# Routing of a mixture of experts: one-hot products in f32r on the full array, expert biases in two f32r parts, top four found in the dense stage, first gather issued in the routing stage

**Profiler page.** How to read it: one execution, slowest core, us unless ns; L and a number is a source line. 1 busy time by engine, 2 the same in 40 slices (tenths; PEclk the granted TensorE clock), 3 DMA queues, 4 the chain that set the end, 5 groups by cost and what they waited for, 6 DMA issues and landing times. The chain is left out here.

```text
span 2820.5 us, 40435 instructions
## 1 busy us (share of the span) xinstructions
PE 2594.1 (92%) x13520; PEld 2084.8 (74%) x13521; DVE 1812.0 (64%) x2583; ACT 1489.3 (53%) x1956; POOL 322.0 (11%) x324
## 2 busy tenths in 40 slices
PE   6999899995989989679999999999999999999993
PEld 5888644434878668377978888789889888988882
DVE  3231377755330432677888887887888697788884
ACT  4111355443321432356676776776776676767774
POOL 0000023320000000211111021112111111211110
PEclk9999799986999999589999999999999999999997
DMA  4111000002520032278898898988898898889894
GB/s 157 60 45 45 1 0 1 1 1 84 185 88 32 1 107 98 65 265 280 255 296 272 294 312 255 315 291 260 275 335 255 253 310 261 247 272 340 279 334 166
DMA packets 362309, 521.31 MB, mean 185 GB/s; under 512 B 13569, under 2 KB 306433, under 8 KB 362210
## 3 DMA queue, kind: packets, MB, share of 16 engines
q1 hardware_dynamic: 351058, 481.36, 51.5%
q0 software_dynamic: 11184, 39.07, 5.8%
HBM read 483.29 MB, written 37.10 MB: 184 GB/s over the span
## 5 line engine op out<-in xcount | busy, mean ns | idle before, releaser
L1519 ACT CAST first_w_hi<-w_raw 128x2048 fp32r<-128x2048 f32 x256 | 518.7, 2049 | 51.0 <-PE ps L1920 51.0
L1882 PE MATMUL ps<-e_x_parts,first_w_hi 128*128 128x320 f32 x1824 | 475.4, 347 | 0.0
L1882 PEld LDWEIGHTS ps<-e_x_parts,first_w_hi 128*128 128x128 f32 x1824 | 343.6, 188 | 0.2
L1525 DVE TENSOR_TENSOR e_more_lo<-w_raw,first_w_hi 128x2048 fp32r<-128x2048 f32 x130 | 297.0, 2285 | 0.0
L1525 DVE TENSOR_TENSOR e_more_lo<-e_more_raw,e_more_hi 128x2048 fp32r<-128x2048 f32 x129 | 294.4, 2283 | 1.3 <-ACT e_more_hi L1519 1.3
L1525 DVE TENSOR_TENSOR first_w_lo<-w_raw,first_w_hi 128x2048 fp32r<-128x2048 f32 x128 | 292.5, 2286 | 0.0
L1880 PE MATMUL ps<-e_x_parts,first_w_lo 128*128 128x160 f32 x1216 | 290.7, 239 | 1.2 <-DVE e_x_parts L1550 1.2
L1880 PE MATMUL ps<-e_x_parts,e_more_lo 128*128 128x160 f32 x1216 | 288.1, 237 | 0.0
L1519 ACT CAST e_more_hi<-e_more_raw 128x2048 fp32r<-128x2048 f32 x130 | 255.1, 1972 | 61.4 <-PE ps L1920 53.4
L1880 PEld LDWEIGHTS ps<-e_x_parts,first_w_lo 128*128 128x128 f32 x1216 | 233.5, 192 | 1.6 <-issue 1.6
L1880 PEld LDWEIGHTS ps<-e_x_parts,e_more_lo 128*128 128x128 f32 x1216 | 232.1, 191 | 0.0
(11 more groups left out here) (335 smaller groups left out, 5724.0 us busy)
## 6 DMA issues: line engine op xcount, KB each, us to landing
w_raw<-in_w_gate_up_dram SPq DMA_DIRECT2D x196, 1024.0 KB, 5.9
e_more_raw<-in_w_gate_up_dram SPq DMA_DIRECT2D x66, 1024.0 KB, 5.3
w_raw<-in_w_down_dram SPq DMA_DIRECT2D x64, 1024.0 KB, 6.0
e_more_raw<-in_w_down_dram SPq DMA_DIRECT2D x64, 1024.0 KB, 7.2
w_raw<-in_w_in_dram SPq DMA_DIRECT2D x12, 1024.0 KB, 5.2
w_raw<-in_w_xkv_dram SPq DMA_DIRECT2D x8, 1024.0 KB, 5.5
mix_y<-in_x_dram SPq DMA_DIRECT2D x8, 512.0 KB, 4.4
w_raw<-in_w_out_dram SPq DMA_DIRECT2D x4, 1024.0 KB, 5.0
```

The source lines that it names most:

```text
L1519: nc.scalar.copy(dst, src).then_inc(hi_done, 1)
L1525: nc.vector.tensor_tensor(dst, src, hi.bitcast(f32), ALU.subtract).then_inc(lo_done, 1)
L1882: last = nc.tensor.matmul(bank, w_hi[s][:, tile], xp[:, kk, :], start=False, stop=(kk == KT - 1), skip_group_check=True)
```

**Starting point.**

| what | value |
|---|---|
| median of 3 runs | 2815.39 us (2814.98 to 2823.26) |
| the profiled execution | 2822.29 us, span 2820.5 us |
| mean granted TensorE clock | 0.943 |
| busy share of the span | PE 92%, PEld 74%, DVE 64%, ACT 53%, POOL 11% |

**Computes.**

```python
def moe_ffn(h, w_router, b_router, w_gate_up, b_gate_up, w_down, b_down):
    logits = (h @ w_router).astype(jnp.float32) + b_router.astype(jnp.float32)   # 1024 x 32
    top_val, top_idx = lax.top_k(logits, TOP_K)                                  # TOP_K = 4
    gates = jax.nn.softmax(top_val, axis=-1).astype(h.dtype)
    ...   # tokens sorted by expert, cut into blocks: row_tok, row_gate, block_e
    def expert_block(args):
        xe, e = args
        gu = xe @ w_gate_up[e] + b_gate_up[e]
        g = jnp.minimum(gu[:, 0::2], SWIGLU_LIMIT)
        up = jnp.clip(gu[:, 1::2], -SWIGLU_LIMIT, SWIGLU_LIMIT)
        glu = g * jax.nn.sigmoid(g * SWIGLU_ALPHA)
        return ((up + 1.0) * glu) @ w_down[e] + b_down[e]

    yb = lax.map(expert_block, (xb, block_e)).reshape(n_rows, d)
    return jnp.zeros_like(h).at[row_tok].add(yb * row_gate[:, None])
```

**Patch.** In the dense stage VectorE adds the bias and finds the top eight of a token tile as soon as its logits are there (the logits of two tiles lie in two PSUM banks in turn). In the routing stage all operands of the one-hot products are f32r, the gate as two parts (so three columns of `worth` an item, not two), and the second of the two products of a pair takes 128 weight columns, not 32. The count products come ahead of the transposes of the biases, the running sum over tiles is one scan, the fields of the item table come ahead of the slots, and the four products by `pos` are one. The biases are f32r in a high and a low part where they were bf16 in three; GpSimd has no part in it, and 64 zero rows fill the array. GpSimd issues the gathers of item 0 in the routing stage, once each row table is written. In the expert stage the low parts of units 0 and 1 are made where they were ready before, and item 0's row parts come ahead of units 1 to 4. Buffers `fold`, `xg` and `y` are merged or moved. The core of the diff:

```diff
+                def pick(t):
+
+                    if t == 0:
+                        dve.wait_ge(r_in, 64)
+                    dve.wait_ge(logit_done, t + 1)
+                    nc.vector.tensor_tensor(logits[:, t, :], ps[:, 6 + t % 2, 0:NE], br[:, :], ALU.add
+                                            ).then_inc(picked, 1)
+                    dve.wait_ge(picked, 3 * t + 1)
+                    nc.vector.max(k.best[:, t, :], logits[:, t, :]).then_inc(picked, 1)
+                    dve.wait_ge(picked, 3 * t + 2)
+                    nc.vector.max_index(k.besti[:, t, :], k.best[:, t, :], logits[:, t, :]).then_inc(picked, 1)
...
-                            last = nc.tensor.matmul(ps[:, 6, (t - 2) * NE:(t - 1) * NE], ht[:, (t - 2) % 2, kk, :],
+                            last = nc.tensor.matmul(ps[:, 6 + t % 2, 0:NE], ht[:, (t - 2) % 2, kk, :],
...
+                V.tensor_tensor(some_member[:, 0], hot[:, :, 0, :], hot[:, :, 1, :], ALU.add)
+                step(V.tensor_tensor(some_member[:, 1], hot[:, :, 2, :], hot[:, :, 3, :], ALU.add))
+                step(V.tensor_tensor(member[:, :, :], some_member[:, 0], some_member[:, 1], ALU.add))
+                dve.wait_ge(made, 8)
+                V.tensor_copy(ones[:, :], one_row[:, :])
+                step(V.tensor_scalar(not_before[:, :], tri_made[:, :], 0.0, None, ALU.min), "member")
...
+                step(V.tensor_copy(gate_hi[:, :], k.gates[:, :, :].rearrange(flat)))
+                step(V.tensor_tensor(gate_lo[:, :], k.gates[:, :, :].rearrange(flat), gate_hi[:, :].bitcast(f32),
+                                     ALU.subtract))
+
+                dve.wait_ge(mm_done, 1)
+                total = ps[:, 1, 0:TT * NE]
+                step(V.tensor_tensor_scan(base[:, :, :].rearrange("p e t -> p (e t)"),
+                                          keep_sum[:, :, :].rearrange("p e t -> p (e t)"), total, 0.0, ALU.mult, ALU.add))
+                counts = base[:, :, TT - 1]
...
+                step(V.tensor_tensor(pos[:, :, :], before, base[:, :, :].rearrange("p e t -> p t e"), ALU.add))
+                step(V.tensor_tensor(pick[:, :, :, :], hot[:, :, :, :], bc(pos[:, :, :], (P, TT, TOPK, NE), 2), ALU.mult))
...
-                    V.tensor_tensor(in_off[:, q4, :], bc(count_row[:, :], wide, 1), bc(off4, wide, 2), ALU.is_equal)
+                    V.tensor_tensor(in_off[:, q4, :], bc(count_row[:, :], wide, 1), bc(off[:, q4], wide, 2), ALU.is_equal)
                     step(V.tensor_tensor(in_item[:, q4, :], bc(count_row[:, 0:ITEMS], narrow, 1),
-                                         bc(item4, narrow, 2), ALU.is_equal))
-                    V.tensor_tensor(worth[:, q4, 0, :], in_item[:, q4, :], bc(tok4, narrow, 2), ALU.mult)
-                    step(V.tensor_tensor(worth[:, q4, 1, :], in_item[:, q4, :], bc(gate4, narrow, 2), ALU.mult),
-                         f"worth{h}")
-
-                step(V.tensor_scalar(cmpe[:, :], end_i[:, :], part[:, 0:1], None, ALU.is_le))
-                step(V.tensor_reduce(ie[:, :], cmpe[:, :], AX, ALU.add))
-                step(V.tensor_tensor(ie3[:, :, :], bc(count_row[:, 0:NE], (P, 3, NE), 1),
-                                     bc(ie[:, 0:1], (P, 3, NE), 2), ALU.is_equal), "ie3")
-                for row, got in ((start_i[:, :], si), (counts, ni)):
-                    step(V.tensor_tensor(t32[:, :], ie3[:, 0, :], row, ALU.mult))
-                    step(V.tensor_reduce(got[:, :], t32[:, :], AX, ALU.add))
-                step(V.tensor_tensor(ji[:, :], part[:, :], si[:, :], ALU.subtract))
-                step(V.scalar_tensor_tensor(out=left[:, :], in0=ji[:, :], scalar=-float(CAP), in1=ni[:, :], op0=ALU.mult,
-                                            op1=ALU.add))
-                step(V.tensor_scalar(fields[:, 0:1], ie[:, :], float(NE - 1), None, ALU.min))
-                step(V.tensor_scalar(fields[:, 1:2], left[:, :], float(BLOCK), None, ALU.is_gt))
-                step(V.tensor_copy(fields[:, 2:3], end_i[:, NE - 1:NE]))
-                step(V.tensor_copy(fi[:, :], fields[:, :]), "fields")
-                for u in range(SOME_LO):
-                    split_lo(u)
-
-                dve.wait_ge(mm_done, 3)
+                                         bc(itemj[:, q4], narrow, 2), ALU.is_equal))
+                    for p, value in enumerate((tokid[:, q4], gate_hi[:, q4].bitcast(f32), gate_lo[:, q4])):
+                        last = V.tensor_tensor(worth[:, q4, p, :], in_item[:, q4, :], bc(value, narrow, 2), ALU.mult)
+                    step(last, f"worth{h}")
...
+                dve.wait_ge(mm_done, 4)
+                for b, n_at, at in ((0, BLOCK, 0), (1, REST, BLOCK - REST)):
+                    token, hi, lo = (ps[at:at + n_at, 2 + b, c * ITEMS:(c + 1) * ITEMS] for c in range(3))
 
                     step(V.tensor_scalar(spare[0:n_at, :, b], token, 0.0, part[0:n_at, 0:1], ALU.is_ge, ALU.mult))
                     step(V.scalar_tensor_tensor(out=k.rows[0:n_at, :, b], in0=token, scalar=float(SEQ),
-                                                in1=spare[0:n_at, :, b], op0=ALU.add, op1=ALU.add))
-                dve.wait_ge(mm_done, 4)
-                step(V.tensor_copy(k.sel[:, :], ps[0:3 * NE, 4, 0:P]))
+                                                in1=spare[0:n_at, :, b], op0=ALU.add, op1=ALU.add), f"rows{b}")
+                for b, n_at, at in ((0, BLOCK, 0), (1, REST, BLOCK - REST)):
+                    token, hi, lo = (ps[at:at + n_at, 2 + b, c * ITEMS:(c + 1) * ITEMS] for c in range(3))
+                    step(V.tensor_copy(spare[0:n_at, :, b], hi))
+                    step(V.tensor_tensor(k.slot_gate[0:n_at, :, b], lo, spare[0:n_at, :, b], ALU.add))
+                step(V.tensor_copy(k.sel[:, :], ps[:, 4, 0:P]))
+                dve.wait_ge(b_hi, 2)
+                dve.wait_ge(blank, 3)
+                step(V.tensor_tensor(k.bias[NE:2 * NE, 2 * D:3 * D], b_down_row[:, :],
+                                     k.bias[0:NE, 2 * D:3 * D].bitcast(f32), ALU.subtract))
...
+                for b, n_at in ((0, BLOCK), (1, REST)):
+                    pool.wait_ge(v, marks[f"rows{b}"])
+                    nc.gpsimd.indirect_dma_start(
+                        out=k.xg[0:n_at, b, :], out_offset=None, in_=k.h_rows,
+                        in_offset=bass.IndirectOffsetOnAxis(ap=k.rows[0:n_at, 0, b:b + 1], axis=0)
+                    ).then_inc(k.x_first, 16)
...
             def _(pe):
-                pe.wait_ge(made, 7)
+                pe.wait_ge(v, marks["member"])
+                m = member[:, :, :].rearrange("p t e -> p (t e)")
+                nc.tensor.matmul(ps[:, 1, 0:TT * NE], ones[:, :], member[:, :, :].rearrange("p t e -> p e t"), start=True, stop=True).then_inc(mm_done, 1)
+                nc.tensor.matmul(ps[:, 0, 0:TT * NE], not_before[:, :], m, start=True, stop=True).then_inc(mm_done, 1)
                 pe.wait_ge(b_in, 32)
-                pairs = b_raw[:, :].rearrange("p (f c two) -> p f two c", two=2, c=P)
+                pairs = k.b_raw.rearrange("p (f c two) -> p f two c", two=2, c=P)
                 for t in range(16):
                     last = nc.tensor.transpose(ps[:, 5, t * NE:(t + 1) * NE], pairs[:, t // 2, t % 2, :],
                                                k.ident[0:NE, 0:NE])
                 last.then_inc(b_turned, 1)
-                pe.wait_ge(v, marks["member"])
-                m = member[:, :, :].rearrange("p t e -> p (t e)")
-                nc.tensor.matmul(ps[:, 0, 0:TT * NE], upper[:, :], m, start=True, stop=True).then_inc(mm_done, 1)
-                nc.tensor.matmul(ps[:, 1, 0:TT * NE], ones[:, :], m, start=True, stop=True).then_inc(mm_done, 1)
+                pe.wait_ge(v, marks["ie"])
+                nc.tensor.transpose(ps[:, 4, 0:P], ie4[:, :, :].rearrange("p a e -> p (a e)"), k.ident[:, :]
+                                    ).then_inc(mm_done, 1)
                 for q in range(Q):
                     if q % (Q // 4) == 0:
                         pe.wait_ge(v, marks[f"worth{q}"])
-                    for b, at in ((0, slice(0, BLOCK)), (1, slice(BLOCK, CAP))):
-                        last = nc.tensor.matmul(ps[0:at.stop - at.start, 2 + b, 0:2 * ITEMS], in_off[:, q, at],
+                    for b, at in ((0, slice(0, BLOCK)), (1, slice(REST, CAP))):
+                        last = nc.tensor.matmul(ps[:, 2 + b, 0:3 * ITEMS], in_off[:, q, at],
                                                 worth[:, q, :, :].rearrange("p a b -> p (a b)"), start=(q == 0),
                                                 stop=(q == Q - 1))
                 last.then_inc(mm_done, 1)
-                pe.wait_ge(v, marks["ie3"])
...
+                split_hi(0)
+                nc.scalar.copy(k.bias[0:NE, 0:2 * D].rearrange("p (f two c) -> p f two c", two=2, c=P),
+                               k.b_raw.rearrange("p (f c two) -> p f two c", two=2, c=P)).then_inc(b_hi, 1)
```

(124 more changed lines are left out.)

84 lines of the change are left out of this document (26 added, 58 removed).

**After the run.** New time over old: 0.9829, so faster.

The changed kernel took 2769.07 us (median of 4 runs, 2767.83 to 2773.26) beside 2817.14 us for the kernel before: a ratio of 0.9829, with a 95% interval of 0.9809 to 0.9848, or 48 us less. A second session of the same two kernels gave 0.9865 (0.9836 to 0.9894): 2774.59 us beside 2812.09 us, 38 us less. The profiled execution after took 2767.83 us, its span is 2766.1 us, its mean granted clock 0.956.

A forecast was written before the change was run, and what follows sets the result against it. The prediction took the routing's serial chain, ahead of an expert loop that keeps TensorE busy, as the bound. Tables 32 us sooner, plus 8 for the gather, minus 2 for low parts, gave 38 us less: 2777 us, between 2769 and 2787 us.

The forecast's parts named there:

- TensorE 4 us behind VectorE where it was 26 us behind: Routing's one-hot products: 128 matmuls of 39.54 us become 64, so TensorE ends 4 us behind VectorE, 22 us gained.
- The top four under the dense matmuls: Ahead of the routing: the top four of six tiles move under dense matmuls, about 3.5 us sooner.
- The count products, the scan, one product for four and no GpSimd beside VectorE: Routing on VectorE: about 5 us from count products and scan, about 5 us from one product and no GpSimd.
- the fields moved ahead and a third part of `worth`: Routing on VectorE: losses of 2.8 us for the fields and 2.3 us for the third part.
- The early gather and what follows the tables: Tables to first expert matmul: about 8 us of 15.37 us go, against perhaps 2 to 3 us for low parts.
- in the loop the bias matmuls have as many columns as before: Expert loop: the bias matmuls keep their column count; no gain or loss there entered the sum.
- The other side: Expert loop: late low parts and f32r bias products stall TensorE a microsecond per item, about 2820 us; no separate chance given.

**Why the prediction was right about the routing and short as a whole.**

Foretold were 2777 us, 38 us less, all of it from the routing; measured were 2769.07 us, 48 us less, and 38 us less in a second session.

**The main cause** of the measured gain is the end of a wait for TensorE in the routing. Before, 128 f32 matmuls, 128 and 32 weight columns in turn, took 39.54 us at 1.2 GHz, and the row table was begun 26.0 us after VectorE had made its last operand. After, 64 f32r matmuls took 15.30 us and it was begun 3.9 us after: 22.1 us of the 36.6 us by which the way from the last dense sum to the first expert matmul shrank (105.8 to 69.3 us). With the products narrow again but in f32r they took 14.76 us, and that way was 68.8 us, so the data type does this by itself. With the products wide but in f32, in the otherwise unchanged kernel before, they took 17.75 us, that way 87.2 us, and the kernel 0.9941 of its time: width alone does most of it as well, as TensorE then goes to 2.4 GHz (granted clock 0.83 over the products, where it was 0.50). The two are two cures for one wait, not two gains.

**The routing, foretold as 38 us less, was 36.6 us less.** Of its terms:
- TensorE 4 us behind VectorE where it was 26 us behind, 22 us: right (3.9 us, 22.1 us less). The reason given, half as many matmuls, was only part of it: in f32 and wide, with nothing else changed, a matmul took 139 ns (17.75 us for 128) where it had been 309 ns, so what f32 cost before was also the 1.2 GHz and the weight loads' idle time of 0.34 and 0.20 us at the changes of width; which of these two cost how much was not told apart.
- The top four under the dense matmuls, 3.5 us: right (4.2 us, with the shorter last addition).
- The count products, the scan, one product for four and no GpSimd beside VectorE, against the fields moved ahead and a third part of `worth`: foretold as 6 us beyond the top four (last `worth` at 1163 us, not 1172.8 us), measured 5.8 us. The terms named for it, 5 + 5 - 2.8 - 2.3 us, add up to 4.9 us only, so the forecast of this part lay 1.4 us above its own sum. The `cmpq` operation of the same shape took 2.01 us before, beside a GpSimd operation of 2.11 us, and 0.43 us after with none beside it. The parts of this term were not tried one by one.
- The early gather and what follows the tables, 6 us less (8 us for the gather, 2 us lost to low parts): 3.7 us less from the written row tables to the first expert matmul. This term was too large. With the gather put back into the expert stage the way from the last dense sum to the first expert matmul was only 1.8 us longer (71.1 to 69.3 us). The early gather ends VectorE's 4.60 us wait for the rows, but the meeting of the engines at the stage's end then comes 2.9 us later behind GpSimd.

**The step that failed is that the sum holds the routing alone and puts at nothing all that lies behind it ("in the loop the bias matmuls have as many columns as before") and ahead of it.** The part behind it, the expert loop, was 4.9 us less (1600.9 to 1596.1 us), which with the routing makes 41.5 us; the rest of the 48 us is the part ahead, told below. The bias matmuls are not it: one takes 0.23 us to the next in f32r as in bf16. Before, TensorE stood still for 3.3 us between item 0, with 32 rows more than a block, and item 1, without, and then ran at 1.2 GHz for some 5 us. That halt, of 3.2 to 3.5 us, was there in all four profiles with f32 one-hot products (loops of 1599.5 to 1601.3 us; two of them name ScalarE as its end, two no engine) and in none of the four with f32r (1595.2 to 1596.3 us). f32 puts 64 more matmuls into TensorE's stream ahead of the loop, so the place of the code is the likely reason; with the products in f32 in the changed kernel the time was 2784.14 us against 2774.59 us, by its profile 5.6 us from the routing and 5.1 us from this.
**The rest lies ahead of the changed code and is in the main chance.** In the first pair of profiles the changed kernel was 12.9 us ahead before it reached any changed code, since TensorE went to 2.4 GHz sooner in the attention (granted clock 0.91 and 1.00 in 340 to 380 us against 0.76 and 0.67). Five profiles with the changed kernel's code up to there have the last dense sum at 1100.0 to 1109.6 us, three with the code before at 1105.6 to 1113.7 us. So the same code ahead of the routing differs by 8 to 10 us between programs. Within one program the whole run varies as much: 2767.3 to 2778.9 us in eight runs of the changed kernel, 2807.6 to 2824.6 us in 34 of the kernel before. The Trainium skill, "TensorE: Matmul & The Clock Gate", section "What's actually happening", says that the gate's window runs freely and does not start anew with a kernel; the trace agrees in that the clock rose at different times in the same code. Sessions of few runs then gave 48 us and 38 us for a change whose own part is 41.5 us. Over all sessions, the 34 runs of the kernel before have a median of 2813.6 us and the 8 of the changed kernel one of 2770.7 us, 43 us less. So most of what the 48 us have above 41.5 us is luck of the runs. Whether the two kernels also differ a little there on average stays open: the two profiles of the changed kernel as it is are the earliest of the eight (1100.0 and 1100.8 us).

**The other side.** The stall in every item through low parts put off and f32r bias products did not come. With the halt present in both, the loop took 1601.2 us in the changed kernel with f32 one-hot products, which has the new bias products and the late low parts, and 1600.9 us in the kernel before.

**What to carry to other kernels.**

A train of small f32 products whose weight widths alternate can hold TensorE at 1.2 GHz though it looks busy (39.78 of 40.00 us here): before shortening it, read the granted clock of its window, and try equal widths or f32r, since either may be enough. Moving a DMA issue ahead of a barrier pays only what is left after the barrier has waited for the engine that issues it. And cut two profiles at the first changed line before explaining a difference: of the 54.4 us between these two spans 12.9 us came before it.

**What the runs showed of the hardware that was not expected.**

- 128 f32 matmuls took 39.54 us with 128 and 32 weight columns in turn and 116 moving columns (granted clock 0.50), 17.75 us with 128 weight columns throughout (0.83), and 20.85 us with those and 174 moving columns (0.91). With f32r the widths made no such difference: 14.76 us in turn and 15.30 us wide, both at 0.50.
- A halt of 3.2 to 3.5 us at the first change of branch in the expert loop came and went with 64 f32 matmuls more or less ahead of the loop, as did one instruction transfer (40 or 39), and cost about 5 us with the clock's fall.
- The same attention code began its last product between 597.0 and 607.3 us in five profiles. The two that were early (597.0 and 597.7 us) had a granted clock of 0.93 and 0.91 over 340 to 360 us, the other three (603.2 to 607.3 us) 0.76.
